# A two-block sequence kernel: products of a group issued in three rounds, idle products, shared layer entries and paired contexts

## The edit

1. `three` is gone. `blocks` goes over the whole group three times: w_hi x_hi for all (i, k), then w_hi x_lo, then w_lo x_hi. The panel begins when w_hi is done (job v excepted); x_hi pieces are waited for in the first round, x_lo pieces in the second, and the raw buffer's semaphore (w_lo done) ahead of the third. ff2 waits in the same way by halves.
2. SP issues no weight before the four pieces of x have landed. PE runs 12 products of 128 x 128 on `ones` ahead of the first sums, 10 ahead of `norm`, and 8 ahead of the last `ln_centre` (`keep_clock`; results unused).
3. `bu(2m+1)` is no longer a step of its own for m < 7: its two parts are issued inside `stick_scores(m+1)`, one ahead of each of the two score products.
4. After the heads, the split of ctx stands ahead of s5_y and s5_gelu, and the load of the sigmoid tables behind s5_gelu.
5. At the layer entries ACT writes u_hi straight from h (no tmp, no copy); POOL makes tmp for the tiles 0 to 3 (`modulate` on POOL, tensor_scalar, signals `u_rows`), DVE for the tiles 4 to 7 between its u_lo. `within` is 1 at the ada panels 7 and 11 of the second layer's numbering.
6. `context` runs for two heads at once (`weighted_pair`), at h = 3, 5, 7, 9, and ahead of `turn`; DVE's part likewise once a pair.
7. The last `ln_affine`: ACT does 5 tiles, DVE 3.

In the diff the first `modulate` is POOL's and the last DVE's; between them stands ACT's, cut to its loop. The lines from `if hd:` on belong to `stick_scores`.

```diff
+    step("keep_clock", 12)
     for j in range(4):
         norm_sums(0, j)
+    step("keep_clock", 10)
...
         if m + 1 < HEADS:
             step("stick_scores", m + 1)
-        step("bu", 2 * m + 1)
+        else:
+            step("bu", 2 * m + 1)
...
+    step("split", "ctx")
     step("s5_y", WT - 1)
+    step("s5_gelu")
     step("table_set", "sigmoid_and_others")
-    step("split", "ctx")
-    step("s5_gelu")
...
+            if h >= 3 and h % 2:
+                step("context", l, h - 3)
             if 1 <= h <= HEADS:
                 step("turn", l, h - 1)
-            if h >= 2:
-                step("context", l, h - 2)
...
+        if l == LAYERS - 1:
+            step("keep_clock", 8)
...
-            within = RAW if PANELS[at]["split"] else 2
+            within = RAW if PANELS[at]["split"] else 1 if PANELS[at]["layer"] and PANELS[at]["n"] in (7, 11) else 2
...
+            for j in range(4):
+                sp.wait_ge(sem(f"x_landed{j}"), 16)
...
+            def modulate(l, _):
+                pool.wait_ge(sem("scale1"), over("scale1", l))
+                for j in range(2):
+                    pool.wait_ge(sem("ln_rows"), over("ln_rows", l - 1, j))
+                    for i in (2 * j, 2 * j + 1):
+                        pool.tensor_scalar(tmp[:, i, :], h[:, i, :], scale1[:, i:i + 1], shift1[:, i:i + 1], ALU.mult,
+                                           ALU.add).then_inc(*(k.event("u_rows", l, j) if i % 2 else k.step()))
...
                     for i in (2 * j, 2 * j + 1):
-                        fn(tmp[:, i, :], h[:, i, :], ACT.Identity, bias=shift1[:, i:i + 1],
-                           scale=scale1[:, i:i + 1]).then_inc(*c.step())
-                    fn(u_hi[:, 2 * j:2 * j + 2, :], tmp[:, 2 * j:2 * j + 2, :], ACT.Copy).then_inc(*c.event("hi", ("u", l), j))
+                        fn(u_hi[:, i, :], h[:, i, :], ACT.Identity, bias=shift1[:, i:i + 1],
+                           scale=scale1[:, i:i + 1]).then_inc(*(c.event("hi", ("u", l), j) if i % 2 else c.step()))
...
+            def modulate(l, _):
+                low_halves(first_splits(find("q_lat", l, 0)["s"] + 1, ahead))
+                for j in (2, 0, 1, 3):
+                    if j >= 2:
+                        for i in (2 * j, 2 * j + 1):
+                            ts(tmp[:, i, :], h[:, i, :], scale1[:, i:i + 1], shift1[:, i:i + 1], ALU.mult, ALU.add).then_inc(*c.step())
+                    else:
+                        dve.wait_ge(sem("u_rows"), over("u_rows", l, j))
+                        low(("u", l), j)
+                    if j == 1 or j == 3:
+                        low(("u", l), 2 if j == 1 else 3)
...
+                def one_pass(w, x, ready):
+                    for i, k in turns:
+                        a, m = widths[i]
+                        if i == 0 and k in ready:
+                            pe.wait_ge(*ready[k])
+                        ins = pe.matmul(pg[g % 2][0:m, i * T:i * T + T], w[:, k, a:a + m], x[:, k, :],
+                                        start=x is x_hi and w is wh and (i, k) == turns[0], stop=w is wl and (i, k) == turns[-1])
+                    return ins
+                one_pass(wh, x_hi, hi_ready)
+                one_pass(wh, x_lo, lo_ready)
+                if lows:
+                    pe.wait_ge(*slot_free(q))
+                one_pass(wl, x_hi, {}).then_inc(sem("groups"), 1)
...
+            def keep_clock(n, _):
+                for _ in range(n):
+                    pe.matmul(p_bu[:, 0:P], ones[:, :], ones[:, :], start=True, stop=True)
...
+                if hd:
+                    bu_ready(2 * hd - 1)
+                    bu_part(2 * hd - 1, 0)
                 pe.matmul(p_z[:, 0:T], k1[rows, f, 0:P], q1[rows, f, :], start=True, stop=True)
+                if hd:
+                    bu_part(2 * hd - 1, 1).then_inc(*event("bu", 2 * hd - 1))
                 pe.matmul(p_z[:, T:T + P], k1[rows, f, P:T], q1[rows, f, P:T], start=True, stop=True).then_inc(*event("z", hd))
...
+            def weighted_pair(values, weights, hd):
+                at = T * (hd // 2 % 2)
+                for i in range(2):
+                    rows = slice(64 * i, 64 * i + 64)
+                    pe.matmul(p_o[rows, at:at + T], values[:, 0, DH * (hd + i):DH * (hd + i) + DH], weights[:, i, 0:T],
+                              start=True, stop=False)
+                for i in range(2):
+                    rows = slice(64 * i, 64 * i + 64)
+                    ins = pe.matmul(p_o[rows, at + P:at + T], values[:, 1, DH * (hd + i):DH * (hd + i) + DH], weights[:, i, T:T + P],
+                                    start=False, stop=True)
+                return ins
```

More of the change, by code:

```diff
@@ L864, in rope_k @@
                 pool.tensor_copy(kf[NOPE:P, :, :], spread(kpe[NOPE:P, :], 2 * ROPE, HEADS, T)).then_inc(*k.event("k_spread", l))
-            steps = dict(panel=panel, gate_ahead=panel, s5_diag=s5_diag, table=table, rope_k=rope_k)
+            steps = dict(panel=panel, gate_ahead=panel, s5_diag=s5_diag, table=table, modulate=modulate, rope_k=rope_k)
             for kind, a, b in ORDER:
@@ L1131, in prescale @@
             def prescale(l, _):
+                act.wait_ge(sem("u_rows"), over("u_rows", l, 1))
                 for j in range(KT):
@@ L1711, in ln, with ln_affine @@
                 scaled(l)
+            def ln_affine(l, _):
+                if l == LAYERS - 1:
+                    before = c.last
+                    for j in range(ACT_TILES, KT):
+                        dve.wait_ge(*before)
+                        dve.tensor_scalar(h[:, j, :], h[:, j, :], col(("ln_g", l), j), col(("ln_b", l), j), ALU.mult,
+                                          ALU.add).then_inc(*c.event("affine_late", j))
             dve.wait_ge(sem("const"), over("const", "all"))
@@ L1733, in sum_tiles @@
                 return ins
-            def three(dst, w_h, w_l, x_h, x_l, first, last_):
-                pe.matmul(dst, w_h, x_h, start=first, stop=False)
-                pe.matmul(dst, w_h, x_l, start=False, stop=False)
-                return pe.matmul(dst, w_l, x_h, start=False, stop=last_)
             def group_start(g):
@@ L1746, in _, with blocks @@
             begun = set()
-            def blocks(q, g, widths, x_hi, x_lo, waits):
+            def blocks(q, g, widths, x_hi, x_lo, hi_ready, lo_ready, lows=True):
                 wh, wl = slot(w_hi, q), slot(w_lo, q)
@@ L1752, in blocks @@
                 turns = [(i, k) for i in range(len(widths)) for k in range(q["kt"])]
-                mixed = len(waits) > 1
-                if mixed:
+                if len(hi_ready) > 1:
                     turns.sort(key=lambda at: at[1])
-                for i, k in turns:
-                    a, m = widths[i]
-                    if i == 0 and k in waits:
-                        pe.wait_ge(*waits[k])
-                    ins = three(pg[g % 2][0:m, i * T:i * T + T], wh[:, k, a:a + m], wl[:, k, a:a + m],
-                                x_hi[:, k, :], x_lo[:, k, :], k == 0 and not (mixed and i),
-                                (i, k) == turns[-1] if mixed else k == q["kt"] - 1)
-                ins.then_inc(sem("groups"), 1)
+                def one_pass(w, x, ready):
[11 more added lines that the diff above has]
+                one_pass(wl, x_hi, {}).then_inc(sem("groups"), 1)
             def panel(p, _):
@@ L1779, in panel @@
                     return
-                pe.wait_ge(*slot_free(q))
-                waits = {}
+                if job == "v":
+                    pe.wait_ge(*slot_free(q))
+                else:
+                    pe.wait_ge(sem("w_hi"), over("w_hi", q["s"]))
+                highs, lows = {}, {}
                 if job == "ff2":
                     ch = n // 2
-                    pe.wait_ge(sem("ff_lo"), over("ff_lo", 2 * ch + 1))
+                    highs = {2 * i: (sem("ff_hi"), over("ff_hi", 2 * ch + i)) for i in range(2)}
+                    lows = {2 * i: (sem("ff_lo"), over("ff_lo", 2 * ch + i)) for i in range(2)}
                     xh, xl = v_hi[(ch + 1) % 2], v_lo[(ch + 1) % 2]
@@ L1789, in panel @@
                     o = OPERANDS[key]
-                    waits = {a: (sem("lo"), over("lo", key, j)) for j, (a, b) in enumerate(o["pieces"])} if key not in begun else {}
+                    if key not in begun:
+                        highs = {a: (sem("hi"), over("hi", key, j)) for j, (a, b) in enumerate(o["pieces"])}
+                        lows = {a: (sem("lo"), over("lo", key, j)) for j, (a, b) in enumerate(o["pieces"])}
                     begun.add(key)
@@ L1807, in panel @@
                     for i in range(2):
-                        blocks(q, g + i, [(P * (2 * i + j), P) for j in range(2)], xh, xl, waits if i == 0 else {})
+                        blocks(q, g + i, [(P * (2 * i + j), P) for j in range(2)], xh, xl, highs if i == 0 else {}, lows if i == 0 else {}, i == 0)
                 elif job == "ukv":
                     for i in range(4):
```

(2 more changed lines are left out.)

51 lines of the change are left out of this document (26 added, 25 removed).

## What the kernel has to compute

```python
# first block
u = rmsnorm(x); u_ssm, q, k, v = split(u @ w_in)
y_ssm = s5_branch(u_ssm)            # 32 groups, a complex state of 64, a scan over the tokens
y_attn = stick_breaking(q, k, v)    # 8 heads of 64
g_ssm, g_attn = split(sigmoid(u @ w_gate + b_gate))
h = x + (g_ssm * (y_ssm @ w_up_ssm) + g_attn * (y_attn @ w_up_attn)) @ w_out
h = h + relu(rmsnorm(h) @ w_ff1)**2 @ w_ff2
x = rmsnorm(h)
# then two hybrid layers
u = x * (1 + scale) + shift         # scale, shift, gate = split(silu(c) @ w_ada + b_ada)
a, b, q_lat, kv_lat, k_rope, c_gate, merge = split(u @ w_in_2)
y_a, y_b = conv branches; y_c = softmax attention of 8 heads @ w_c_out
x = layer_norm(ALPHA * x + gate * ((g_a*y_a + g_b*y_b + g_c*y_c) @ w_o))
```

## Where the time went without the edit

| | us |
|---|---|
| median of 3 executions | 1085.34 (1080.2 to 1085.47) |
| the profiled execution | 1085.24 |
| its span, first to last instruction | 1083.5 |
| PE busy | 1019.8 (94%) in 8072 products |
| PEld / DVE / ACT / POOL busy | 963.2 / 690.2 / 552.3 / 367.9 |
| mean granted clock of PE | 0.975 of 2.4 GHz |
| products of split panels (L1737 to L1739 and the like) | 6936 of the 8072 |

### Its profile

How to read it: one execution, slowest core, us unless ns; L and a number is a source line. 1 busy time by engine, 2 the same in 40 slices (tenths; PEclk the granted TensorE clock), 3 DMA queues, 4 the chain that set the end, 5 groups by cost and what they waited for, 6 DMA issues and landing times.

```text
span 1083.5 us, 19478 instructions
## 1 busy us (share of the span) xinstructions
PE 1019.8 (94%) x8072; PEld 963.2 (89%) x8072; DVE 690.2 (64%) x1041; ACT 552.3 (51%) x642; POOL 367.9 (34%) x151
## 2 busy tenths in 40 slices
PE   5989999899999999978999999999889999999995
PEld 4977777789999999968999999999689999899994
DVE  4859898673425222446867886855557778877553
ACT  4455666545544344356554645543664546446532
POOL 3079881003887878300065430000000556300000
PEclk8999999999999999989999999999898999999998
DMA  8644444666855664463644445553636343564601
GB/s 273 195 157 141 148 149 161 200 213 197 271 181 170 194 191 161 131 207 128 196 130 143 156 156 188 168 190 117 189 122 227 124 155 128 171 193 153 210 5 39
DMA packets 159495, 179.56 MB, mean 166 GB/s; under 512 B 5040, under 2 KB 141744, under 8 KB 159408
## 3 DMA queue, kind: packets, MB, share of 16 engines
q1 hardware_dynamic: 159024, 177.22, 50.8%
q0 software_dynamic: 384, 1.10, 0.3%
HBM read 177.26 MB, written 1.05 MB: 165 GB/s over the span
## 4 chain that ended last, share of the span: by engine, by line
PE 77%; DVE 7%; issue 7%; ACT 4%; DMA 3%; POOL 2%; SPq 0%; ACTq 0%; DVEq 0%; POOLq 0%
PE pg L1737 22%; PE pg L1739 22%; PE pg L1738 22%; PE p_s L1833 2%; ACT w_hi L904 2%; PE p_y L1899 1%; PE p_o L1923 1%; DVE w_lo L1212 1%; PE p_s L1731 1%; DVE rows L1263 1%; DMA raw<-in_w_ff 1%; ACT area L879 1%; DVE area L1221 1%; PE pg L1777 1%; DVE va_lo L1221 1%
## 5 line engine op out<-in xcount | busy, mean ns | idle before, releaser
L1737 PE MATMUL pg<-u_hi,w_hi 128*128 128x256 f32 x1536 | 447.8, 292 | 27.1 <-DVE u_lo L1221 15.8
L1738 PE MATMUL pg<-u_lo,w_hi 128*128 128x256 f32 x1536 | 439.8, 286 | 0.0
L1739 PE MATMUL pg<-u_hi,w_lo 128*128 128x256 f32 x1536 | 439.4, 286 | 0.0
L803 POOL TENSOR_TENSOR w_lo<-raw,w_hi 128x2048 fp32r<-128x2048 f32 x61 | 284.8, 4678 | 322.9 <-ACT w_hi L904 322.9
L1737 PEld LDWEIGHTS pg<-u_hi,w_hi 128*128 128x128 f32 x1536 | 300.1, 195 | 35.6 <-DVE w_lo L1212 17.9
L904 ACT ACTIVATE w_hi<-raw 128x2048 fp32r<-128x2048 f32 (+3 forms) x153 | 275.0, 1803 | 73.7 <-issue 31.3
L1738 PEld LDWEIGHTS pg<-u_lo,w_hi 128*128 128x128 f32 x1536 | 300.3, 196 | 0.7
L1739 PEld LDWEIGHTS pg<-u_hi,w_lo 128*128 128x128 f32 x1536 | 300.0, 195 | 0.0
L1212 DVE TENSOR_TENSOR w_lo<-raw,w_hi 128x2048 fp32r<-128x2048 f32 (+2 forms) x92 | 190.6, 2084 | 62.7 <-ACT w_hi L904 62.6
L910 ACT ACTIVATE area<-pg 128x512 f32<-128x512 f32 (+1 forms) x92 | 54.1, 588 | 152.6 <-PE pg L1739 140.4
L1737 PE MATMUL pg<-vb_hi,w_hi 128*128 128x256 f32 x320 | 91.2, 285 | 5.5 <-DVE area L1239 3.1
(11 more groups left out here) (212 smaller groups left out, 1456.7 us busy)
## 6 DMA issues: line engine op xcount, KB each, us to landing
raw<-in_w_in SPq DMA_DIRECT2D x68, 1024.0 KB, 5.2
raw<-in_w_ff SPq DMA_DIRECT2D x32, 1024.0 KB, 5.7
raw<-in_w_ada SPq DMA_DIRECT2D x24, 1024.0 KB, 5.2
raw<-in_w_gate SPq DMA_DIRECT2D x8, 1024.0 KB, 7.7
raw<-in_w_o SPq DMA_DIRECT2D x8, 1024.0 KB, 5.3
raw<-in_w_out SPq DMA_DIRECT2D x4, 1024.0 KB, 8.6
raw<-in_w_b_out SPq DMA_DIRECT2D x4, 1024.0 KB, 5.1
raw<-in_w_c_out SPq DMA_DIRECT2D x4, 1024.0 KB, 5.0
```

The lines of the kernel that those rows point to most:

```text
L803: pool.tensor_tensor(w_lo[:, s, 0:n], raw[:, r, 0:n], w_hi[:, s, 0:n].bitcast(F32), ALU.subtract).then_inc(sem(f"raw_free{r}"), 1)
L1737: pe.matmul(dst, w_h, x_h, start=first, stop=False)
L1738: pe.matmul(dst, w_h, x_l, start=False, stop=False)
L1739: return pe.matmul(dst, w_l, x_h, start=False, stop=last_)
```

## Measured

New time over old: 0.9874, so faster.

| | before | changed |
|---|---|---|
| median, us | 1083.2 (4 executions, 1080.2 to 1085.5) | 1069.24 (4 executions, 1067.7 to 1071.3) |
| the profiled execution | 1085.24 | 1071.31 |
| its span | 1083.5 | 1069.6 |

The ratio is 0.9874, with an interval of 0.9843 to 0.9905: 1.3% faster, 14 us where 24.7 were forecast. The time lies in the stated range, near its upper end.

A forecast was written before the change was run, and what follows sets the result against it. PE's products at 0.12 us each, plus PE's standstills and half-clock stretches, were taken to bound the kernel. The terms summed to -24.7 us from the profiled 1085.24, giving 1060.5 us; range 1048 to 1073.

The forecast's parts named there:

- kv_lat and a1: Panels in both layers: PE's waits for w_lo go, at a1 also half clock; -3.3 us and -9.0 us.
- w_o 0: Panel in both layers: 36 products instead of 12 left behind the last high piece; +2.4 us for two.
- Contexts: Attention loop: a pair of heads costs what one costs, less 0.7 us given back to DVE; -7.2 us.
- rival D: All products: a new weight tile each time slows their pace, 6.84 us per nanosecond, kernel slower than before; chance 0.03.
- State inputs beside scores: Heads: the products do not overlap and four groups instead of two each cost 0.20 us extra; +2.3 us over six heads.
- rival A: Heads: state inputs and scores do overlap, 8.3 us better than forecast, 1052.2 us; chance 0.12.
- The start: Kernel start: x alone on the queues and idle products end the sums at 9.6 to 10.5 us; -2.2 us.
- Rival C: Contexts, entries and a1: gaps close, but DVE and the half clock give the gain back, 1072 us; chance 0.16.
- Entry of layer 0: First panel: POOL and DVE exclude each other, so the last u_lo at 469.2 us sets the end; -3.7 us.
- rival B: Layer entries: POOL and DVE do not get in each other's way, -3.0 and -2.7 us more, 1054.8 us; chance 0.12.
- Entry of layer 1: First panel: the same sum of POOL's and DVE's work, with no late transfer to save; +1.0 us.
- The passage: From heads to out: up_attn starts sooner, its second panel waits for a bank, up_ssm gains, out loses; -0.5 us.

The follow-up runs named there:

- b_bu: The kernel before with only the state inputs interleaved with the score products: 1086.22 us, ratio 1.0035.
- a_bu_own_step: The changed kernel with the state inputs put back as a step of their own behind the scores: 1064.27 us, ratio 0.9837.
- best_no_fill: The changed kernel with state inputs behind scores, both x_hi rounds together on some first panels, two ACT steps moved, no idle products in the heads: 1052.5 us.
- a_no_xwait: The changed kernel with SP issuing the weights right behind x again: 1070.97 us, ratio 0.989.
- b_rounds: The kernel before with only the three rounds and their later waits: 1079.96 us, ratio 0.9986.
- a_pool_idle: The changed kernel with DVE making all eight tiles of tmp at both layer entries and POOL none: 1069.49 us, ratio 0.9873.

## Afterwards

### Why the prediction was right or wrong

**Right, with its mechanism.** kv_lat and a1: the waits for w_lo went and, at a1, so did the half clock behind them; the bank rules what is left (1.12 us, for ACT's take), as the earlier trace rows said. w_o 0: 36 products instead of 12, +1.35 each. Contexts: two heads for the price of one. The pace of 0.12 us held within and across rounds, so rival D is out (its 6.84 us for each nanosecond should have been 6.94, by the 6936 products, which changes nothing). State inputs beside scores: four groups at 0.20 each, rival A out; `b_bu` and `a_bu_own_step` both show it.

**Wrong: the heads, by 6.6 us.** The step that failed is that the sum has no term for the clock in the heads: everything to 70 us hangs on DVE, said the forecast, and it carried the gain of the start through the heads unchanged, with +2.3 for the forms alone. I costed the clock only where I saw a wait fall away, and took it as 1.00 where the earlier trace rows and the like had it at 1.00 or where a fall was hidden. The fall of the kernel before at 87.6 us stood in front of a wait for DVE and was free; I didn't ask what it costs if it comes 7 us later. It cost 4.8. The interleaving brings a second fall, which cost another 1.7. Of the two, only the second belongs to the change for sure: `best_no_fill` has the first fall on the harmless side again without any edit aimed at it, in `a_no_xwait`, with the same heads, gate 2 starts at 103.62 instead of 106.50, and `b_bu` pays the same 4.8 without the rounds and the new start. How many of the executions that were not profiled have it is not known.

**The start** agrees in its number, -1.8 against -2.2, but partly by luck. The root came at 9.80, in the range of 9.6 to 10.5. Its terms did not hold: the last pieces of x were there at 6.83, not 5.4, and the weights' later start was not hidden, since they landed at 12.98 and ACT had waited 2.80 us for them, so the first panel ends only 0.64 us earlier than before. And `b_bu`, without either edit of the start, reaches the second gate panel 2.1 us earlier than the kernel before, `b_rounds` 0.2 us later. So the 1.8 us are no larger than what one execution differs from the next by, and that the change earns them isn't shown.

**Rival C** came nearest in time (1072) and had half of the reason: the clock gave part of the gain back, but mainly in the heads, and in the attention loop, where the contexts brought their 6.9, DVE gave back only one wait a layer, ahead of ag 1 (0.46 us in layer 0; the forecast had put 0.7 for both).

**Entry of layer 0: right sum, wrong reason.** I added the work of POOL and DVE in one line to 469.2, 10.2 us behind the start of h, and made u_lo what PE waits for. u_lo was done 8.1 us behind it (467.35 to 475.46), PE waits for u_hi, and u_lo could be 1.2 us later for nothing (`a_pool_idle`). The path was the one that the forecast had set aside and that rival B rests on, the last u_hi and 36 products. The exclusion itself exists. The changed kernel's timeline of POOL, while DVE scales h (four operations of two SBUF inputs, 467.35 to 469.85), and just after:

```profile
468.22 1.89 POOL L878 TENSOR_SCALAR area<-h,scale,shift 128x256 f32<-128x256 f32 x1 [16.55 <-DVE h L1312]
...
470.10 1.18 POOL L878 TENSOR_SCALAR area<-h,scale,shift 128x256 f32<-128x256 f32 x2
```

1.89 us for the first, until DVE is through, 0.59 each for the next two. The Trainium skill ("SBUF — State Buffer", on the shared port pair) says that the loser is blocked fully; this row agrees in kind. It ends at 470.11, 0.26 us behind the last of DVE's four, where 0.59 would have been left by a full block. But it is POOL that stood, DVE's h took 2.50 us with POOL or without it, and its u_lo beside POOL took 0.83 instead of 0.69. So the step failed in who pays, and in that POOL, which nothing on the path waits for here, costs nothing by standing. What made up for it is the half clock, 1.6 us where I had put 0.4.

**Entry of layer 1.** The first panel came out at +0.3, by the same path, with 1.7 us of half clock in its last products. The +1.43 is a term that I hadn't: with `within` = 1 at ada panel 11, ACT takes up w_hi of the next panel only behind its wait for the first one's result, and PE waits 1.29 us for it. I had costed that edit only for layer 0, where it takes a 3.7 us wait away.

**ff1 0** was left out although it has the shape of w_o 0 (+1.2). **The passage**: u_lo of up_ssm gained, but the second up_attn panel waited 2.44 us for w_hi, since ACT loads the sigmoid tables between s5_gelu and the split of its weight; I had put that wait on the bank. **End**: the sums as forecast (3.72 against 3.5), the affine tiles 3.38.

### What to carry to other kernels

When an operand comes in pieces, order the rounds by what arrives first and leave the shortest round for last: products per piece keep PE at work while it waits, and what counted here is the number of products behind the last piece. A fall of the clock costs little in front of a wait that it only shortens, and its full price behind it; before you count on shortening what stands in front of a wait for another engine, ask where the half clock that was hidden there will lie. Small products in different array forms are grouped by form, not interleaved.

### What the runs showed of the hardware that I had not expected

Executions of one and the same program lie up to 11.1 us apart (the kernel before on one chip, 1077.15 to 1088.24 us in 17 executions), and the mean granted clock of the execution goes with it. The same kernel on another chip, in 19 executions: 1076.9 and 1077.2 us at a clock of 0.983, 1078.8 to 1080.0 at 0.977, 1083.2 to 1085.4 at 0.972 to 0.975. `best_no_fill`: 1049.2 at 0.993, 1053.9 and 1054.9 at 0.987. In the traces, executions whose start differs by 1 or 2 us have the falls in the heads at other places, in front of a wait or behind it, so a single pair of traces can show 5 us that the medians don't have. That the shift is what moves the falls isn't shown.

The clock also fell with PE never standing still for long. In the changed kernel it fell at 145.87, 51 us behind the last standstill of over 0.3 us; all of PE's work since the gate panel's end at 140.86 had been small float32 products with changes of form. With fewer changes of form (`a_bu_own_step`) it did not fall there. All seven traces with the interleaving have at least one such stretch between 110 and 190 us, none of the seven without it has one. That this holds in other kernels isn't shown.
